# Convolving the first stage's units two at a time, tap by tap in turn, with longer rings and later key sums

### What does this kernel compute?

```python
h = rmsnorm(x, norm_w)
proj = h @ w_in                         # 1024 -> 6176: u_p, z_p, q, k, v, z_d, logits
y_pool = pool_mixer(u_p, pool_w, pool_scale) * silu(z_p)
qkv = silu(depthwise_conv(qkv, conv_w))  # 5 taps over tokens, "SAME" padding
q, k = l2norm(q) * 128 ** -0.5, l2norm(k)
# 8 heads of 128, chunked gated delta rule, forward and over the flipped sequence
o = gated_delta(q, k, v, g, beta) + flip(gated_delta(flip(q), flip(k), flip(v), g', beta'))
y_dn = rmsnorm(o, head_norm_w) * silu(z_d)
y = rmsnorm(x + concat(y_pool, y_dn) @ w_out, final_norm_w)
```

### Which lines change?

Two units (2n and 2n + 1) are convolved together: tap 0 of the one, tap 0 of the other, tap 1 of the one, and so on. The rings grow: 4 rows for 3, 5 accumulators for 4, 3 buffers of squares for 2. To make room, two small buffers share the memory of others, which adds two waits (`x_ps` before the second half of the squares of x, `x_ht` before the logarithm). SiLU runs for the pair before the last, behind the copy of every odd unit, instead of for the last unit behind every copy. Stores go four units behind for two, and the matmuls of the key sums six for three.

```diff
-        ss = sb("ss", [P, 2, OW])
-        root, rstd, eps = sb("root", [P, OW]), sb("rstd", [P, OW]), sb("eps", [P, 1])
+        ss = squares[1][:, 0:2, :]
+        rstd, eps = sb("rstd", [P, OW]), sb("eps", [P, 1])
...
-        NROW, NACC = 3, 4
+        NROW, NACC, NSQ = 4, 5, 3
+        SUMS_BEHIND = 6
...
+        taps_done = lambda u: (u // 2) * 2 * N_TAPS + 2 * N_TAPS - 1 + u % 2
...
-                        if u >= 2:
-                            store(u - 2)
+                        if u >= 4:
+                            store(u - 4)
...
+                        if b and half:
+                            act.wait_ge(x_ps, b)
...
                 def evacuate(u):
                     act.wait_ge(sh.unit_ps, u + 1)
                     if u >= NROW:
-                        act.wait_ge(sh.tap, (u - NROW + 1) * N_TAPS)
+                        act.wait_ge(sh.tap, taps_done(u - NROW))
...
                 def silu(u):
-                    act.wait_ge(sh.tap, (u + 1) * N_TAPS)
+                    act.wait_ge(sh.tap, taps_done(u))
...
-                        if key_of[u] >= 2:
-                            act.wait_ge(sums_done, key_of[u] - 1)
+                        if key_of[u] >= NSQ:
+                            act.wait_ge(sums_done, key_of[u] - NSQ + 1)
...
-                        if u:
-                            silu(u - 1)
+                        if u % 2 and u >= 3:
+                            silu(u - 3)
+                            silu(u - 2)
...
-                        if u - 3 in key_of:
-                            sums(key_of[u - 3])
+                        if u - SUMS_BEHIND in key_of:
+                            sums(key_of[u - SUMS_BEHIND])
...
+                def convolve_pair(u0):
+
+                    for n, tap in enumerate(OTHER_TAPS):
+                        for u in (u0, u0 + 1):
+                            x = UNITS[u]
+                            at = columns(x.block).start - HALO + tap
+                            if n == 0:
+                                dve.wait_ge(sh.evacuated, u + 1)
+                            else:
+                                dve.wait_ge(sh.tap, u0 * N_TAPS + 2 * n - 1 + u % 2)
+                            dve.scalar_tensor_tensor(acc[u % NACC][:, :], row[u % NROW][:, at:at + OWN],
+                                                     sh.conv(x.block, tap, CONV_TILE[x.kind] + x.h), acc[u % NACC][:, :],
+                                                     ALU.mult, ALU.add).then_inc(sh.tap, 1)
...
-                        convolve(dve, sh, u, row[u % NROW], acc[u % NACC][:, :])
+                        if u % 2:
+                            convolve_pair(u - 1)
```

More of the change, by code:

```diff
@@ L291, in stage_first @@
         squares = [sb(f"squares{n}", [P, KT // 2, OW]) for n in range(2)]
-        ss = sb("ss", [P, 2, OW])
-        root, rstd, eps = sb("root", [P, OW]), sb("rstd", [P, OW]), sb("eps", [P, 1])
+        ss = squares[1][:, 0:2, :]
+        rstd, eps = sb("rstd", [P, OW]), sb("eps", [P, 1])
         w_gate = sb("w_gate", [P, KT, (NBS + 2) * 16])
-        NROW, NACC = 3, 4
+        NROW, NACC, NSQ = 4, 5, 3
+        SUMS_BEHIND = 6
+        assert N_FIRST % 2 == 0
         row = [sb(f"row{n}", [P, BW]) for n in range(NROW)]
         acc = [sb(f"acc{n}", [P, OWN]) for n in range(NACC)]
-        sq = [sb(f"sq{n}", [P, OWN]) for n in range(2)]
+        sq = [sb(f"sq{n}", [P, OWN]) for n in range(NSQ)]
         logits_t = sb("logits_t", [32, OW])
@@ L303, in stage_first @@
         x_in = [sem(f"x_in{n}") for n in range(NX)]
-        own_in = sem("own_in")
         x_sq, x_red, x_ps, x_root = map(sem, ("x_sq", "x_red", "x_ps", "x_root"))
@@ L359, in load_x @@
                     if b == OWN_B:
-                        sp.dma_start(sh.own_raw[:, :, :], a["x_own"]).then_inc(own_in, 16)
+                        sp.dma_start(sh.own_raw[:, :, :], a["x_own"]).then_inc(front_in, 16)
                         return
@@ L409, in _ @@
                 sp.dma_start(sh.gc_rows[P:NSH, :], gct[0:NSH - P, 1, :]).then_inc(gc_stored, 16)
-                store(N_FIRST - 2)
-                store(N_FIRST - 1)
+                for u in range(N_FIRST - 4, N_FIRST):
+                    store(u)
                 load_weight(sp, a, sh, N_TILES_FIRST + RING_FIRST)
                 for n in range(NACC):
-                    sp.wait_ge(stored[n], N_FIRST // NACC * 16)
+                    sp.wait_ge(stored[n], len(range(n, N_FIRST, NACC)) * 16)
                 sp.wait_ge(gc_stored, 32)
@@ L420, in square @@
                     if b:
-                        act.wait_ge(*((own_in, 16) if b == OWN_B else (x_in[b % NX], (b // NX + 1) * 16)))
+                        act.wait_ge(*((front_in, 32) if b == OWN_B else (x_in[b % NX], (b // NX + 1) * 16)))
                         act.wait_ge(x_red, 2 * b)
                     for half in range(2):
+                        if b and half:
+                            act.wait_ge(x_ps, b)
                         if b == 0:
@@ L432, in take_root @@
                     w = width(b)
-                    act.activation(root[:, 0:w], X_BANK[:, 0:w], ACT.Ln, bias=eps[:, :], scale=1.0 / D
+                    if b:
+                        act.wait_ge(x_ht, b)
+                    act.activation(rstd[:, 0:w], X_BANK[:, 0:w], ACT.Ln, bias=eps[:, :], scale=1.0 / D
                                    ).then_inc(x_root, 1)
                     act.wait_ge(x_root, 2 * b + 1)
-                    if b:
-                        act.wait_ge(x_ht, b)
-                    act.activation(rstd[:, 0:w], root[:, 0:w], ACT.Exp, scale=-0.5).then_inc(x_root, 1)
+                    act.activation(rstd[:, 0:w], rstd[:, 0:w], ACT.Exp, scale=-0.5).then_inc(x_root, 1)
                 def logits_out(b):
@@ L472, in silu @@
                         act.wait_ge(silu_done, u + 1)
-                        if key_of[u] >= 2:
-                            act.wait_ge(sums_done, key_of[u] - 1)
-                        act.activation(sq[key_of[u] % 2][:, :], acc[u % NACC][:, :], ACT.Square).then_inc(sq_done, 1)
+                        if key_of[u] >= NSQ:
+                            act.wait_ge(sums_done, key_of[u] - NSQ + 1)
+                        act.activation(sq[key_of[u] % NSQ][:, :], acc[u % NACC][:, :], ACT.Square).then_inc(sq_done, 1)
                 def gate_exps():
@@ L522, in _ @@
                             norm_root()
+                silu(N_FIRST - 2)
                 silu(N_FIRST - 1)
@@ L588, in sums @@
                     for c in range(CH):
-                        last = pe.matmul(SUM_BANK[:, key * CH + c:key * CH + c + 1], sq[key % 2][:, c * P:(c + 1) * P],
+                        last = pe.matmul(SUM_BANK[:, key * CH + c:key * CH + c + 1], sq[key % NSQ][:, c * P:(c + 1) * P],
                                          sh.const("ones")[:, 0:1], start=True, stop=True)
```

### What does the profiler show before the change?

The page is one execution under the profiler, slowest core; times in us unless marked ns, Lnnn a source line. Parts: engine busy times, 40 slices in busy tenths (PEclk is TensorE's granted clock), DMA queues, the critical chain, the costliest instruction groups (busy, mean ns, idle before and its releaser), DMA issues. The chain is left out here.

```text
span 1122.9 us, 21970 instructions; the slowest of 8 cores (1101.7 to 1122.9 us)
## 1 busy us (share of the span) xinstructions
PE 971.3 (86%) x8110; PEld 906.3 (81%) x8110; DVE 755.5 (67%) x1488; ACT 639.4 (57%) x1440; POOL 502.7 (45%) x713
## 2 busy tenths in 40 slices
PE   2799799979786998999999898988778988899887
PEld 1688688879785997988999897888778877889765
DVE  3889878789744577887777595687845453553584
ACT  4677677337454565666777576576535544434662
POOL 2344444111247543675366457445726656651010
PEclk9899989989977898999999998999979998899899
DMA  6644333222364455445653565565464465532562
GB/s 187 173 121 137 110 86 90 77 71 81 88 155 117 135 163 142 133 132 149 170 155 93 171 193 150 159 176 135 116 205 129 129 198 130 147 112 70 169 222 96
DMA packets 176138, 153.66 MB, mean 137 GB/s; under 512 B 56080, under 2 KB 143520, under 8 KB 175008
## 3 DMA queue, kind: packets, MB, share of 16 engines
q1 hardware_dynamic: 150128, 138.23, 43.3%
q10 hardware_dynamic: 25904, 14.03, 4.1%
HBM read 115.23 MB, written 36.99 MB: 136 GB/s over the span
## 5 line engine op out<-in xcount | busy, mean ns | idle before, releaser
L227 POOL TENSOR_TENSOR w_lo<-w_raw,w_hi 128x1024 fp32r<-128x1024 f32 x88 | 214.5, 2440 | 345.1 <-ACT w_hi L221 343.5
L268 DVE SCALAR_TENSOR_TENSOR be_acc<-own_raw,vecs_sb,be_acc 128x256 f32<-128x256 f32 x288 | 214.9, 750 | 31.4 <-ACT be_acc L256 23.6
L268 DVE SCALAR_TENSOR_TENSOR fi_acc<-fi_row,vecs_sb,fi_acc 128x256 f32<-128x256 f32 x256 | 177.8, 705 | 35.5 <-ACT fi_acc L256 28.4
L248 PE MATMUL bank<-fi_x_hi,w_hi 128*128 128x260 f32 x512 | 153.1, 299 | 3.7 <-POOL fi_x_lo L540 3.4
L248 PE MATMUL bank<-fi_x_hi,w_lo 128*128 128x260 f32 x512 | 148.7, 290 | 0.0
L248 PE MATMUL bank<-fi_x_lo,w_hi 128*128 128x260 f32 x512 | 148.6, 290 | 0.0
L248 PE MATMUL bank<-x_late_hi,w_hi 128*128 128x260 f32 x384 | 116.6, 304 | 18.9 <-POOL w_lo L227 10.5
L221 ACT ACTIVATE w_hi<-w_raw 128x1024 fp32r<-128x1024 f32 x88 | 93.7, 1064 | 53.2 <-DMA w_raw<-in_w_tiles 53.2
L248 PE MATMUL bank<-x_own_hi,w_hi 128*128 128x272 f32 (+1 forms) x384 | 115.8, 302 | 7.8 <-POOL w_lo L227 7.8
L248 PE MATMUL bank<-x_own_lo,w_hi 128*128 128x272 f32 (+1 forms) x384 | 115.6, 301 | 0.0
L248 PE MATMUL bank<-x_late_lo,w_hi 128*128 128x260 f32 x384 | 114.9, 299 | 0.0
(11 more groups left out here) (236 smaller groups left out, 2287.5 us busy)
## 6 DMA issues: line engine op xcount, KB each, us to landing
w_raw<-in_w_tiles SPq DMA_DIRECT2D x88, 512.0 KB, 4.3
sc_k<-kvq_rows SPq DMA_DIRECT2D x36, 256.0 KB, 4.3
sc_dmat<-gc_rows SPq DMA_DIRECT2D x36, 256.0 KB, 5.8
l_rows<-sc_lt SPq DMA_DIRECT2D x36, 256.0 KB, 5.3
sc_tm<-t_rows SPq DMA_DIRECT2D x36, 256.0 KB, 4.7
sc_v<-kvq_rows SPq DMA_DIRECT2D x36, 256.0 KB, 6.6
kvq_rows<-be_acc ACTq DMA_DIRECT2D x69, 128.0 KB, 3.4
kvq_rows<-fi_acc SPq DMA_DIRECT2D x64, 128.0 KB, 3.4
```

The lines of the kernel that those rows point to most:

```text
L227: pool.tensor_tensor(sh.w_lo[weight_slot(t)][:, :, :], sh.w_raw[raw_slot(t)][:, :, :], sh.w_hi[weight_slot(t)][:, :, :].bitcast(F32), ALU. ...
L248: last = pe.matmul(bank[:, 0:width], w[:, k, :], v[:, k, part], start=(m == 0), stop=(m == 3 * KT - 1))
L268: dve.scalar_tensor_tensor(acc, row[:, at + tap:at + tap + OWN], sh.conv(x.block, tap, CONV_TILE[x.kind] + x.h), acc, ALU.mult, ALU.add).t ...
```

### What were the times without the change?

| | us |
|---|---|
| median of three runs | 1130.68 (1122.59 to 1153.45) |
| the profiled execution, its own time | 1124.73 |
| span of its slowest core (5) | 1122.9 |
| spans of all cores | 1101.7 to 1122.9 |
| busy over the span: PE, DVE, ACT, POOL | 971.3, 755.5, 639.4, 502.7 |
| taps of the first stage on DVE (256) | 177.8 |
| first and last start of these taps | 40.3, 306.2 |
| from 120 to 180 us (60 us): PE busy, DVE busy, granted clock | 52.9, 49.8, 0.94 |
| wait of PE for the gates' arithmetic on DVE | 7.9 |

### What was expected?

In first-stage rounds neither PE nor DVE was full; they waited in turn. Getting 12 us of PE idle and 3 us of clock back, with the last pair ending 1.3 us later, gave about -14 us from 1125: 1111 us, range 1098 to 1125.

### What happened to the run time?

Slower: a run takes 2.1% more time than it did.

The changed kernel takes 1146.82 us (median of 4 runs) against 1126.63 us for the kernel before on the same chip: a ratio of 1.0207, 95% interval 1.0155 to 1.0258. It is slower by 1.6 to 2.6%. Each ratio compares fast executions alone, and one of the changed kernel's four was slow (1182.93 us, with a granted clock near 0.81 on one die), so that a ratio is not the quotient of the medians. The profiled executions agree: the median over the eight cores of the span goes from 1112.7 to 1135.7 us, and the median start of the last tap of the first stage from 304.2 to 330.9 us. The time is lost in the first stage, and the later stages hand nearly all of it on (23 of 27 us).

A forecast was written before the change was run, and what follows sets the result against it.

The forecast's parts named there:

- The taps: DVE, first stage: taking two units in turn saves 0.09 us a tap, 256 x 0.09 = 23 us of DVE work.
- The waits that were to vanish: First stage: ACT's 46.6 us for convolutions, DVE's 27.6 us for ACT's copies and PE's 12.2 us for squares; all three addressed.
- 12 us of it back: PE, first-stage rounds from 50 to 200 us: of 18 us idle, sum waits included, 12 us were expected back.
- The sums six behind: PE, first stage: key sums six units behind should remove nearly all of the 12.2 us wait for squares.
- The clock: First-stage rounds: another 3 us back where the granted clock dips after PE's gaps, 0.94 in that stretch.
- The way to a slower time that was named: Bursts from pairs start DVE's gate chain a pair late; its 7.9 us wait grows, giving about 1135 us; over 2% slower: 0.03.

### Why was the prediction wrong?

It said 1111 us with a range of 1098 to 1125; the kernel took 1146.8 us, 1.6 to 2.6% more than before. The loss has two causes, and each was enough without the other. Stores that go out four units behind hold up ScalarE's copies (1.0159 of the time before, without any pair), and long gapless stretches of VectorE hold up GpSimd's low parts of the weights, for which TensorE waits (1.0205, with the stores early). The prediction had a term for neither, and the 12 us that it expected back for TensorE did not come back even with both out of the way.

- **The taps.** Taking two units in turn was to save 0.09 us a tap. It does: eight taps take 3.25 us instead of 4.01 us, as independent scalings do (3.29 us). This step held.
- **The waits that were to vanish.** ACT's wait for the convolution fell from 49.5 to 1.4 us up to 345 us, and PE's 12.2 us for the squares of the key sums went. This held too. That ACT would then copy without waiting did not: DVE's wait for ACT's copies was to shrink, and it grew from 28.4 to 79.7 us.
- **"12 us of it back" for PE.** This is the step that failed first. With pairs, longer rings and later sums, but the stores early and the taps of a pair one unit after the other, PE lost its 12.2 us of waiting for squares and waited more for the low parts of the weights. The two waits together went from 18.0 to 16.3 us on the slowest cores, and the kernel took 1.0027 of the time before (1.0001 to 1.0053). The loop of the single raw weight buffer (low part, load, high part, low part) was close behind the waits that were removed, and the sum had no term for it: ACT's wait for loaded weights went from 19.9 to 42.2 us in that run.
- **The stores, a term left out: the first main cause.** Stores were moved to four units behind while the ring grew only from 4 to 5 accumulators. The gap between a store's place in the program and the copy that needs its buffer shrank from two units to one, and in the queue that store stands behind a weight load which waits for the low part. The store of a SiLU that was done at 150.3 us went out at 155.48 us, and ACT waited 8.60 us for it, 91.4 us for stores in all on the slowest core. With the stores four behind and no pairs at all the kernel was at 1.0159 (1.0120 to 1.0199); the same kernel with stores two behind was at 0.9999.
- **The cheaper taps have a price: the second main cause.** Independent taps behind the eight scalings of a block make one gapless stretch of DVE, and a low part that becomes ready late in it does not get in before its end. A low part of 2.5 us takes 6.4 to 6.9 us there, once a round, and the next load, the next high part and PE all wait for it; PE's wait for low parts went from 0.3 to 30.7 us up to 300 us. With the stores early and all taps in turn the kernel was at 1.0205 (1.0165 to 1.0244); with the taps in order it was at 1.0027, and with only 7 of the 32 pairs in order, the first of each round, where that low part falls, at 1.0039 (1.0012 to 1.0067). The Trainium skill says of the ports that VectorE and GpSimd share, in "SBUF — State Buffer", "SBUF: two separate sides", that they are an exclusive lock which the first to start holds for a whole instruction while the other blocks. The traces agree that one of the two blocks (a tap of 0.48 us takes 2.58 us beside a low part), but not on for how long: a low part that came 2.8 us or more after the start of a gapless stretch waited not for one instruction but for the end of the stretch, in one place a stretch with 24 taps. One that came within 2.3 us of the start got in at the next instruction. Why the age of the stretch matters is open.
- **The sums six behind.** They were to be pure gain. Behind a delayed low part they hold ACT: with the stores early it waited 19.8 us for them, and sums five behind brought that kernel from 1.0205 to 1.0111 (1.0046 to 1.0176). In the changed kernel itself this wait is 0.5 us on the slowest core and up to 8.3 us on others.
- **The clock.** A gain of 3 us was expected from fewer dips. PE waited more instead, and the median over the cores of the mean granted clock fell from 0.948 to 0.934.
- **The way to a slower time that was named**, a gate chain begun a pair late, is there but small: PE's wait on the gates' arithmetic grew from 7.9 to 9.3 us.

The two main causes don't add up. Each alone gives 1.6 to 2.1%, and both together 2.1%: mending the stores alone left the time where it was (1.0205 against 1.0207). That both stretch the same loop explains it, but this is read from the program and the waits and not shown by a run of its own. The run that would have kept the late stores with pairs in order was not made; that they are enough by themselves is shown only without pairs. How the two causes share the loss of the changed kernel is therefore not settled.

### What carries over to other kernels?

When a step is moved later in an in-order queue, count how many places lie between it and the first waiter, and look at what stands ahead of it there; a longer ring doesn't help if the lag grows by more than the ring. Before taking gaps out of VectorE, look for GpSimd work on the path that becomes ready late in a long run of VectorE instructions: the gaps may be where that work gets in, and here it was enough to keep them where it falls. When a wait is removed, look for the loop that is nearly as long; here 12.2 us of waiting for squares went, and TensorE waited 10.5 us more for low parts.

### What did the runs show of the hardware?

- Eight `scalar_tensor_tensor` of 128x256 float32 take 4.0 us as two chains of four, one after the other, and 3.25 us with the two chains in turn, though the profile gives nearly the same median duration for one (485 ns, and 475 to 478 ns). The difference lies in how closely they follow each other, and only a stretch of the timeline shows it.
- The Trainium skill says in "VectorE: DVE Perf Modes", "The DRAIN you can't avoid", that eight copies take the same time with a semaphore after each as with one at the end. No run here leaves a semaphore out. These taps raise one each in both forms, and they differ by 0.76 us for eight. What differs is whether a tap waits for its direct neighbour or for the tap two places back.
- GpSimd's `tensor_tensor` of 128x1024 takes 2.4 us alone. In the changed kernel it takes 4.2 to 6.9 us when it becomes ready 2.8 us or more after the start of a gapless stretch of VectorE's (56 cases on eight cores), and in another run it ends 2.2 us behind 24 taps. When it becomes ready within 2.3 us of the start (136 cases) it takes at most 2.72 us and VectorE waits. Where the next tap depends on the one that runs, it goes first even 3.88 us after the start (2.36 us).
